# Multiplying half of layer 1's adaLN gate chunk between the two layers, in its own PSUM bank

**Profiler page.** How to read it: one execution, slowest core, us unless ns; L and a number is a source line. 1 busy time by engine, 2 the same in 40 slices (tenths; PEclk the granted TensorE clock), 3 DMA queues, 4 the chain that set the end, 5 groups by cost and what they waited for, 6 DMA issues and landing times.

```text
span 592.5 us, 7840 instructions
## 1 busy us (share of the span) xinstructions
PE 540.7 (91%) x3140; PEld 347.7 (59%) x3140; DVE 280.7 (47%) x479; ACT 221.8 (37%) x381; POOL 17.0 (3%) x74
## 2 busy tenths in 40 slices
PE   3797999999999999999939999999986999999992
PEld 1466977867756444443327896886775634444331
DVE  3527894794382122222377398489347102222332
ACT  2415645543256222221135364553233632222210
POOL 3004000000000000000000000000000000000000
PEclk9898999999999999999987999999996999999997
DMA  8999955992999999999998644498295399999931
GB/s 311 388 387 367 405 176 198 403 376 72 398 408 411 414 415 412 414 413 413 400 386 321 233 146 140 165 423 339 87 399 226 145 367 410 405 413 414 416 127 74
DMA packets 51726, 189.77 MB, mean 320 GB/s; under 512 B 4618, under 2 KB 4698, under 8 KB 44260
## 3 DMA queue, kind: packets, MB, share of 16 engines
q1 hardware_dynamic: 50464, 185.62, 80.2%
q0 software_dynamic: 896, 2.45, 1.3%
q10 hardware_dynamic: 324, 1.13, 0.6%
HBM read 188.12 MB, written 1.06 MB: 319 GB/s over the span
## 4 chain that ended last, share of the span: by engine, by line
PE 74%; DVE 16%; ACT 3%; DMA 3%; issue 2%; DVEq 0%; SPq 0%; ACTq 0%
PE ps L1512 19%; PE ps L1538 10%; PE ps L1307 8%; PE ps L1415 7%; PE ps L1492 6%; PE ps L1300 5%; PE ps L1223 5%; PE ps L1552 5%; DVE wlo L773 4%; DMA raw<-in_w_ada_dram 3%; DVE work L934 2%; PE ps L1256 1%; DVE cbc L987 1%; DVE tokmaj L929 1%; PE ps L1246 1%
## 5 line engine op out<-in xcount | busy, mean ns | idle before, releaser
L773 DVE TENSOR_TENSOR wlo<-raw,whi 128x1024 fp32r<-128x1024 f32 x64 | 75.4, 1221 | 27.1 <-ACT whi L491 26.8
L491 ACT ACTIVATE whi<-raw 128x1024 fp32r<-128x1024 f32 x64 | 65.1, 1055 | 30.9 <-PE ps L1300 14.3
L1512 PE MATMUL ps<-raw,qkT 128*64 128x512 f32 x256 | 58.3, 597 | 1.6 <-ACT work L724 1.6
L1164 DVE SCALAR_TENSOR_TENSOR work<-ps,cw,work 128x256 f32<-128x256 f32 x16 | 10.9, 684 | 102.7 <-ACT work L718 102.7
L1538 PE MATMUL ps<-raw,work 128*64 128x512 f32 x256 | 58.0, 598 | 0.0
L1512 PE MATMUL ps<-raw,cbc 128*64 128x512 f32 x256 | 57.2, 594 | 0.0
L1223 PE MATMUL ps<-raw,c_rep 128*32 128x512 f32 x384 | 46.3, 615 | 11.8 <-DMA raw<-in_w_ada_dram 11.8
L1300 PE MATMUL ps<-act_hi,whi 128*128 128x256 f32 x192 | 54.9, 286 | 0.0
L1300 PE MATMUL ps<-act_hi,wlo 128*128 128x256 f32 x192 | 54.3, 283 | 0.0
L1300 PE MATMUL ps<-act_lo,whi 128*128 128x256 f32 x192 | 54.3, 283 | 0.0
L1153 DVE TENSOR_TENSOR v_sb<-ps,gates 128x512 f32<-128x512 f32 x32 | 22.1, 691 | 64.6 <-PE ps L1538 64.6
(11 more groups left out here) (231 smaller groups left out, 820.7 us busy)
## 6 DMA issues: line engine op xcount, KB each, us to landing
raw<-in_w_ada_dram SPq DMA_DIRECT2D x40, 1024.0 KB, 11.7
raw<-in_w_gate_dram SPq DMA_DIRECT2D x64, 512.0 KB, 8.2
raw<-in_w_up_dram SPq DMA_DIRECT2D x64, 512.0 KB, 9.7
raw<-in_w_down_dram SPq DMA_DIRECT2D x32, 1024.0 KB, 11.4
raw<-in_w_in_dram SPq DMA_DIRECT2D x24, 1024.0 KB, 14.5
raw<-in_w_ada_dram SPq DMA_DIRECT2D x16, 512.0 KB, 11.7
raw<-in_w_out_dram SPq DMA_DIRECT2D x8, 1024.0 KB, 6.6
gates<-gate_line POOLq DMA_DIRECT2D x2, 1024.0 KB, 4.9
```

The source lines that it names most:

```text
L491: act.activation(whi[:, slot(n), :], raw[:, r, (i % 2) * 1024:(i % 2 + 1) * 1024], ACT.Copy).then_inc(hi_done, 1)
L773: dve.tensor_tensor(wlo[:, slot(n), :], raw[:, ring_slot[("w", l, i // 2)], (i % 2) * 1024:(i % 2 + 1) * 1024], whi[:, slot(n), :].bitcast ...
L1512: ins = pe.matmul(ps[i * SLOTS:(i + 1) * SLOTS, 0, :], hg[p // 2 % 2][:, k, c0:c0 + SLOTS], ws[i][:, :, kk, :], start=(k == 0), stop=(k == ...
```

**Timings so far.**

| what | value |
|---|---|
| median of 3 runs | 594.25 us (594.14 to 594.74) |
| the profiled execution's own time, and its span | 594.27 us, 592.5 us |
| PE, DVE, ACT, POOL busy | 91%, 47%, 37%, 3% of the span |
| DMA | 189.77 MB, mean 320 GB/s |
| chain that ended last, by engine | PE 74%, DVE 16%, ACT 3%, DMA 3%, issue 2% |

**Task.**

```python
for l in range(DEPTH):                                   # DEPTH = 2
    mod = (silu(c) @ w_ada[l] + b_ada[l])[:, None, :]    # w_ada[l]: 1024 x 6144
    shift1, scale1, gate1, shift2, scale2, gate2 = jnp.split(mod, 6, axis=-1)
    h = rmsnorm(x, norm1_g[l]) * (1.0 + scale1) + shift1
    u = h @ w_in[l]                                      # 1024 x 3072
    ...                                                  # short conv, attention with q/k norm and rotary
    x = x + gate1 * (y_mix @ w_out[l])
    h2 = rmsnorm(x, norm2_g[l]) * (1.0 + scale2) + shift2
    x = x + gate2 * hier_moe(h2, ...)                    # 16 experts, top 2 in the best group
```

**Patch.** For layer 1 the first four units of G are loaded right behind the first two units of `w`, that is ahead of ten units of layer 1's input weights, and are multiplied at the turn, behind the last scatter of layer 0, into bank 3. VectorE adds bank 3 to the bias row (`gate_part`) between the two token scalings and the activation split. The other four units are multiplied in two groups of two where there were groups of four, into bank 6, and `gate_row` adds them. The transposes at the turn use bank 7 in place of bank 3. Layer 0 is as it was. A branch for overfull experts, not taken with these inputs, moves from bank 3 to bank 4.

```diff
@@ stream @@
-            stream += [("a", chunk_of[("G", l)], k) for k in range(KD)]
+            stream += [("a", chunk_of[("G", l)], k) for k in range(4 * int(l > 0), KD)]
...
                 stream += [("w", l + 1, u) for u in range(2)]
+                stream += [("a", chunk_of[("G", l + 1)], k) for k in range(4)]
@@ ScalarE, norm_evac @@
-                for bank in banks:
-                    act.wait_ge(xT_done, 4 * m + bank + 1)
-                    for j in (2 * bank, 2 * bank + 1):
+                for pair in pairs:
+                    act.wait_ge(xT_done, 4 * m + pair + 1)
+                    bank = (FIRST_BANKS if m == 0 else TURN_BANKS)[pair]
+                    for j in (2 * pair, 2 * pair + 1):
@@ VectorE @@
                 dve.wait_ge(gate_bias, 32 * (l + 1))
+                dve.wait_ge(gate_part, l)
                 dve.tensor_tensor(mod_rows[:, :], ps[:, 6, :], mod_rows[:, :], ALU.add).then_inc(gate_row_ready, 1)
...
                     for t in range(T):
                         token_scale(2 * l, t)
+                    dve.wait_ge(ada_used, units_before[chunk_of[("G", l)]] + 4)
+                    dve.wait_ge(gate_bias, 32 * (l + 1))
+                    dve.tensor_tensor(mod_rows[:, :], ps[:, 3, :], mod_rows[:, :], ALU.add).then_inc(gate_part, 1)
                 if l > 0:
                     activation_parts(l, range(4))
@@ TensorE @@
-            def ada_acc(kind, l, ks):
+            def ada_acc(kind, l, ks, bank=6, first=0):
...
-                        ins = pe.matmul(ps[32 * i:32 * i + 32, 6, :], c_rep[:, row, :],
+                        ins = pe.matmul(ps[32 * i:32 * i + 32, bank, :], c_rep[:, row, :],
                                         raw[:, ring_slot[unit], i * 512:(i + 1) * 512],
-                                        start=(k == 0), stop=(k == chunk_units[q] - 1), skip_group_check=True)
+                                        start=(k == first), stop=(k == chunk_units[q] - 1 or bank != 6 and k == ks[-1]),
+                                        skip_group_check=True)
...
-                    transposes(2 * l)
+                    transposes(2 * l, TURN_BANKS)
...
-                ada_acc("G", l, range(0, 4))
+                if l == 0:
+                    ada_acc("G", l, range(0, 4))
+                else:
+                    ada_acc("G", l, range(4, 6), first=4)
                 pe.wait_ge(rope_done, T * (l + 1))
                 qk_transposes(0)
                 qk_transposes(1)
-                ada_acc("G", l, range(4, 8))
+                if l == 0:
+                    ada_acc("G", l, range(4, 8))
+                else:
+                    ada_acc("G", l, range(6, 8), first=4)
                 pe.wait_ge(qkT_ready, 2 * l + 2)
...
                 scatter(NP - 1)
+                if l + 1 < L:
+                    ada_acc("G", l + 1, range(0, 4), bank=3)
                 pe.wait_ge(over_known, l + 1)
```

More of the change, by code:

```diff
@@ L27 @@
 PAIR_BANK = (0, 2, 0, 2)
+FIRST_BANKS = (0, 1, 2, 3)
+TURN_BANKS = (0, 1, 2, 7)
+X_BANKS = (0, 1, 2, 4)
 PASSES = ((0, 0), (0, 1), (1, 0))
@@ L164, in trunk @@
         gate_row_ready = sem("gate_row_ready")
+        gate_part = sem("gate_part")
         gate_out = sem("gate_out")
@@ L511, in root, with norm_evac @@
                                bias=eps_col).then_inc(rstd_root, 1)
-            def norm_evac(m, banks):
+            def norm_evac(m, pairs):
                 act.wait_ge(mod_ready, m + 2 if m > 0 else 1)
-                for bank in banks:
-                    act.wait_ge(xT_done, 4 * m + bank + 1)
-                    for j in (2 * bank, 2 * bank + 1):
+                for pair in pairs:
+                    act.wait_ge(xT_done, 4 * m + pair + 1)
+                    bank = (FIRST_BANKS if m == 0 else TURN_BANKS)[pair]
+                    for j in (2 * pair, 2 * pair + 1):
                         ins = act.activation(hf[:, j, :], ps[:, bank, (j % 2) * S:(j % 2 + 1) * S],
@@ L736, in _ @@
                     for k in range(KD):
-                        ins = act.activation(hfx[:, k, :], ps[:, k // 2, (k % 2) * S:(k % 2 + 1) * S],
+                        ins = act.activation(hfx[:, k, :], ps[:, X_BANKS[k // 2], (k % 2) * S:(k % 2 + 1) * S],
                                              ACT.Identity, scale=mod_t[:, 1, 1, k:k + 1],
@@ L1601, in _ @@
                     pe.wait_ge(yg_ready, 2 * NP * (l + 1))
+                    pe.wait_ge(moe_added, T * (l + 1))
                     for k in range(KD):
@@ L1604, in _ @@
                             c0 = (k % 2) * S + t * P
-                            ins = pe.transpose(ps[:, k // 2, c0:c0 + P], tokmaj[:, t, k * P:(k + 1) * P], ident[:, :])
+                            ins = pe.transpose(ps[:, X_BANKS[k // 2], c0:c0 + P],
+                                               tokmaj[:, t, k * P:(k + 1) * P], ident[:, :])
                     ins.then_inc(x_in, 1)
                     pe.wait_ge(x_hf, l + 1)
-                    pe.wait_ge(moe_added, T * (l + 1))
                     for e in range(NE):
```

**Predicted.** The prediction took TensorE as the limit in layer 1's gate chunk, with VectorE waiting behind it. Gate chunk 4.3 us plus clock 0.4 us gave 4.7 us saved, hence 589.5 us, range 587.8 to 592.0.

**After the run.** The edit hardly moved the run time (-0.34%).

The changed kernel took 591.03 us (median of 22 runs, 590.05 to 594.43) against 593.80 us (median of 22 runs of the kernel before, 590.66 to 595.35). The ratio is 0.9966, with a 95% interval of 0.9952 to 0.9981: faster by about 2.0 us (0.0034 x 594; the interval gives 1.1 to 2.9), where 4.7 us were forecast. The profiled execution after took 591.10 us, with a span of 589.3 us.

What follows compares the result with a forecast made beforehand.

Steps and rivals of the forecast that it cites:

- The gain at the gate chunk: Ahead of layer 1's scores: TensorE reaches them 4.6 us earlier, VectorE loses 4.24 us of idle time; counted as 4.3 us.
- TensorE's wait of 1.00 us for the last unit's load: Layer 1's gate chunk: the late load's wait goes, since the remaining units reuse slots that are free long before.
- displaced input weight: Layer 1's input weights: displaced ones land some 11 us later, still ahead of their split.
- VectorE's added 0.68 us: At the turn: VectorE's added work, forecast as 0.69 us, fits in the 2.75 us in which it waits for ScalarE.
- The idle time at the turn: Ahead of the transposes at 310.81: four units, 3.64 us, fit TensorE's idle 7.85 us; last lands near 307, multiplied by 308 to 309.
- slower alternative: At the turn: last unit lands at 310 or later, half clock, branch behind; layer 1 over 5 us late, 596 us; slower 0.05.
- The clock: Transposes and first matmuls at the turn: if a busier TensorE keeps its clock up, up to 1.5 us gained; 0.4 counted.

**Why the prediction was too high.**

**The main cause.** TensorE's program has a branch for overfull experts, whose body is never run with these inputs, between the four gate units that the change put between the two layers (at the turn) and the transposes that start layer 1. It jumps over this body, 464 matmuls and transposes, and from the last matmul ahead of it to the first one behind it 5.7 us pass, while a block of code is fetched. Before the change this ran while TensorE waited 7.85 us for VectorE and cost nothing; with four gate units ahead of it, the last of which ended at 308.90 us, it ended 4.47 us behind the data. With the branch taken out at the turn the transposes of the changed kernel started with their data, 4.4 us earlier, and layer 1's scores came 2.6 us earlier. In the three traces in which the jump is hidden or gone (branch out, body cut to three semaphore increments, DMA engines quiet) the scores stand 65.2 to 65.4 us behind the last scatter matmul of layer 0; in the three in which it shows, 67.1 to 68.0; in the kernel before, 69.98. So the far jump took 1.7 to 2.9 us of a gain of 4.6 to 4.8 us at the scores. The timed runs agree for two of these kernels, with ratios to the kernel before of 0.9923 without the branch and 0.9888 with the short body, against 0.9966. But they do not separate the cases by themselves: two kernels that keep the far jump, one with the branch's register read ahead of the gate units and one with the gate units behind the branch, reached 0.9930 and 0.9929.

**The gain at the gate chunk: right.** The prediction counted 4.3 us for taking half of the gate chunk out of the stretch ahead of layer 1's scores, which TensorE was busy with and VectorE waited for. From the first projection matmul to the scores the kernel before took 56.98 us (372.55 - 315.57), and the changed kernel without the branch, at the same clock and with the same turn, 52.41 us (368.15 - 315.74): 4.57 us less. TensorE's wait of 1.00 us for the last unit's load is gone, as said. No engine waited for a displaced input weight in 316 to 372 us of the changed kernel, and VectorE's added 0.68 us cost nothing: from its first token scaling to the first projection matmul it is 5.57 us in the kernel before and in the changed one without the branch.

**The idle time at the turn: the step that failed.** The prediction held the added work against TensorE's idle 7.85 us, found that it fits, and put its cost at nothing: last unit landed near 307 us, multiplied by 308 to 309. Both came out (307.05, 308.90). What it did not price is the branch behind the units; it named it only in its slower alternative, for a last unit that lands at 310 us or later. Idle time in the profile was taken for free time, but by the gaps measured in the other kernels some 5.7 us of the 7.85 held the jump (an estimate, since in that trace it is hidden), which the trace does not show as busy. The transposes came 4.4 us late in the changed kernel's trace (12.68 us behind the last scatter matmul, against 8.24). That 591.03 us still lies in the forecast range of 587.8 to 592.0 does not speak for this step.

**The time at which the last unit ended** varies: 6.96 us behind the last scatter matmul in the changed kernel's trace, 4.5 to 4.8 in three other kernels with the units at the same place and the DMA engines full, because there its load had landed earlier; why is not shown. The delay of the transposes is its end plus 5.7 less the 8.2 at which VectorE's scaled tokens are there: 2.2 us in the trace with the register read ahead, and 4.4 in that of the changed kernel. Without the far jump neither would have cost anything.

**The clock: wrong in its reason, and it gave something back.** The prediction counted 0.4 us for a busier turn that keeps TensorE's clock up. It did not: the granted clock fell from 1.00 to 0.50 in the changed kernel too, and without the branch, where the turn is as busy and nothing is late, the first 48 projection matmuls took 12.95 us against 12.87 in the kernel before. These are stretches of the changed kernel (stretch, its length, TensorE busy, granted clock, DMA share, GB/s):

```profile
304.00:306.00 2.00, 1.25 (x12) 1.00 1.03 400
306.00:308.00 2.00, 0.95 (x8) 0.80 1.05 388
...
314.00:316.00 2.00, 1.38 (x7) 0.50 1.05 387
316.00:318.00 2.00, 1.93 (x11) 0.64 1.06 387
318.00:320.00 2.00, 0.65 (x3) 1.00 0.56 206
```

and of the kernel before:

```profile
316.00:318.00 2.00, 2.00 (x6) 0.50 1.01 371
318.00:320.00 2.00, 2.00 (x8) 0.71 0.45 171
```

0.50 is 1.2 GHz and 1.00 is 2.4 GHz. The projection began at 315.57 us in the kernel before, at the lower level, and at 319.35 us in the changed kernel, when the clock was back at 1.00. Its first 48 matmuls took 12.87 us before and 11.17 us after. So of the 4.4 us that the transposes were late, 1.7 us came back. The prediction had no term for a late start; this part is luck.

**The sum.** Turn 4.4 us later, clock 1.7 us back, gate chunk 4.6 us less: 1.9 us gained; the two traces show 1.94 us at the scores, counted from the last scatter matmul (69.98 - 68.04), and the timed runs 2.0 us. The spans of the two traces differ by 3.2 us (592.5 against 589.3): 0.6 us of that lies ahead of the last scatter and 0.6 us behind the scores, and neither is explained.

**What the jump is made of.** Reading the branch's register ahead of the gate units left the gap at 5.65 us, so the register load is not it. Moving the gate units behind the branch moved the gap, 6.09 us, in front of them. Holding the weight loads back, so that the DMA engines stood still, brought the same jump to 3.75 us or less, and the block of instructions moved 0.9 us behind the last gate matmul instead of 2.1 us or more. By this one execution the price is a fetch of code that shares the DMA engines with the weights. The Trainium skill, "Runtime: NRT & Kernel Launch", section "Instruction fetch mechanics", says that a taken branch whose target lies outside the pages held forces a fetch by DMA before execution goes on; the runs agree, with 5.7 us for the far target and no visible cost for the near one. The Trainium skill, "Advanced Engine Details and Errata", section "Control Flow Timing", states about 108 ns for a compare and branch. The run with the short body does not contradict that, as all of it fits into 3.76 us; for the far jump the measured 5.7 us decides.

Three things stay open. What the jump takes with quiet DMA engines is bounded by 3.75 us, not measured. Cutting the body in the kernel before gave 0.9978 (0.9961 to 0.9996), without a place in the traces; the same unexplained part may be in the 0.9888. And it is not shown why the two kernels that keep the far jump and gained 0.7% came out faster than the changed kernel, whose scores stand within 0.9 us of theirs. Behind the scores the traces differ by up to 2.2 us between layer 1's router and its first experts (16.5 us with the register read ahead, 17.7 in the changed kernel, 18.7 with the gate units behind the branch), and that could cover it for the first of the two but not for the second.

**What to carry to other kernels.**

Before work is put into an engine's idle time, read in that engine's program what else stands in the gap: jumps, fetches and register loads count as idle in a profile, and work put ahead of them pushes them onto the path. A branch whose body is practically never run is cheap only if its usual target is near or if a wait covers it; here the body between the branch and its target left a gap of 5.7 to 6.1 us, of which 2.2 us in one trace and 4.4 us in another stood on the path once the gate units ran ahead of it. When the gain of a change is right in its own stretch and yet the total is half, count both traces from one common event and look where the offset changes sign, because whole times of runs that lie 1 or 2 us apart may not show it.

**What the hardware showed beyond what was expected.**

A far jump on TensorE took 5.65, 5.72 and 6.09 us with the DMA engines full (shares of 1.02 to 1.07), and 3.75 us or less in one execution with them at 0.03: code is fetched through engines that weight loads keep full. And a late start was not paid in full where the clock was low: in the run with the gate units behind the branch TensorE began to work at 308.15, its granted clock was back at 1.00 in 314 to 316 us, and from the first projection matmul to the scores it took 50.64 us (368.82 - 318.18) against 52.41 in the run without the branch.
